# Attention scores from packed high and low parts instead of full float32 products

## The chip, the cores and the metric

The kernel runs on all eight cores of one Trainium2 chip. Each core has a matrix engine (TensorE, PE in the profile), VectorE (DVE), ScalarE (ACT), GpSimd (POOL) and a queue engine (SyncE, SP). The cores do not exchange data: each computes 128 of the 1,024 tokens. The metric is device microseconds of the slowest core; smaller is better.

## The reference, cut to what matters

One encoder block on 1,024 tokens of width 1,024 in float32:

```
u    = rmsnorm(h);  proj = u @ w_in              # attention q,k,v and the inputs of a gated recurrence
q, k = rmsnorm of each head's 64 columns          # 8 heads
s    = (q . k) / 8 + bias, masked to the window   # neighbourhood attention
o_na = softmax(s) @ v
o_hg = the recurrence, forward and backward
h    = h + concat(o_na, o_hg) @ w_out
h    = h + squared_relu(rmsnorm(h) @ w_up) @ w_down
```

The change concerns `q . k` alone, for 128 queries against a window of 576 keys, for each of the 8 heads.

## The kernel before, in words

**Products in two parts.** Nearly every product of the kernel is made from rounded parts. ACT copies a panel of weights (128x2048) into `w_hi` in the type fp32r (line 653), DVE subtracts it from the original into `w_lo` (line 557), and PE makes three products, high by high, low by high and high by low (lines 1311 to 1313). The scores are an exception: they are plain float32 products (line 1567).

**Order of the work.** PE walks through the list `UNITS`: first the gates and values of the recurrence (g4 to hv), then q, the heads' keys in eight units k0 to k7, ten units v0 to v9 of attention values, the output projection (wo) and the MLP (up, dn). Tables written by hand (`MEAN_AFTER`, `ATTENTION_AFTER`, `LEVELS_AFTER`, `HI_BEFORE`, `LO_BEFORE`) hang smaller steps behind units. Every engine runs through the same list in order and waits on semaphores, so a late step delays everything behind it on its engine.

**The path of a key.** A unit k gives 288 keys of a pair of heads: head 2p on rows 0 to 63, head 2p+1 on rows 64 to 127. DVE scales it into `qk_raw` (`qk_input`, line 1103). ACT squares it (line 806), PE takes the mean over a head's rows (`qk_mean`, line 1555, one unit later), ACT makes the inverse root (lines 668 and 669) and DVE multiplies root and weight in (`qk_result`, line 1116), into `kT`. Queries come by the same path as tq0 and tq1 into `q_pairs` (line 1113). `score(s)` then makes two products, one for each head of a pair, each on its own 64 rows; DVE adds bias and mask and takes the minimum (`mask_scores`, line 1134), ACT takes exponents, PE turns them (line 1583). The eight scores stand behind k5, k6 and v0 to v5.

**Beside it.** During k1 to k7, DVE also carries the seven levels of the recurrence inside the core's own tokens (`next_level`, lines 1083 to 1094) and the low parts of panels (line 557). PE's `level` n waits for DVE's level before. POOL has no work of its own, and ACT's own DMA queue carries the bias.

Of the kernel before, what the change touches and what calls it, by code (L numbers as in the profile page):

```python
# [26 lines left out]
P = 128  # L27
# [16 lines left out]
OTHERS = 896  # L44
# [14 lines left out]
C_ID, C_HM, C_DM, C_GN, C_MW, C_NW, C_QK, C_LB, C_SEL = 0, 128, 256, 384, 512, 520, 528, 530, 562  # L59
# [18 lines left out]
UNIT = {u: n for n, u in enumerate(UNITS)}  # L78
# [141 lines left out]
def hybrid_block(nc, w_first, panels, x_own, x_oth, x_win, x_rows, x_tok, consts, lev_masks, na_mask, na_bias, out):  # L220
    ctx = ExitStack()
    with ctx:
        def sem(name):
            return ctx.enter_context(nc.semaphore(name))
# [67 lines left out]
        pT_at = at[0]  # L292
        pT = place("pT", [P, NA_HEADS, 5, P])
        pT_end = at[0]
# [21 lines left out]

        w = [gates_at, gates_end]
        kT_at = w[0]
        kT = over("kT", [P, PAIRS, KEYS], w)
        bias_at = w[0]  # L320
        bias = over("bias", [P, 2, 2, KHALF], w)
        inverse_at = w[0]
        probs = over("probs", [P, 4, KEYS], w)
# [2 lines left out]
        qk_raw = [over("qk_raw0", [P, KHALF], w)]  # L326
        qk_sq = [over("qk_sq0", [P, KHALF], lower), over("qk_sq1", [P, KHALF], upper)]
        w = [v_at, v_end]
        v_win = over("v_win", [P, 5, 512], w)
        q_pairs = over("q_pairs", [P, PAIRS, P], w)  # L330
        qk_raw.append(over("qk_raw1", [P, KHALF], w))
        o_sq = over("o_sq", [P, 512], [near_at, near_end])
        hg_mix = over("hg_mix", [P, 512], [near_at + 2048, near_end])
        headsT = over("headsT", [P, PAIRS, P], [near_at + 4096, near_end])
# [121 lines left out]
        score_done, masked, exp_done, pT_done, pT_act, pT_dve, pv_done = (  # L456
            sem("score_done"), sem("masked"), sem("exp_done"), sem("pT_done"), sem("pT_act"), sem("pT_dve"), sem("pv_done"))
        inverse_done, inverse_spread, inverse_rows = sem("inverse_done"), sem("inverse_spread"), sem("inverse_rows")
        heads_done, min_ready = sem("heads_done"), sem("min_ready")
        g_clamped, g_sig = sem("g_clamped"), sem("g_sig")  # L460
        o_sq_done, o_sum_done, o_rs_done, hg_done = sem("o_sq_done"), sem("o_sum_done"), sem("o_rs_done"), sem("hg_done")
        mixT_hi, mixT_lo = sem("mixT_hi"), sem("mixT_lo")
# [36 lines left out]

        QK_UNITS = [u for u in range(len(UNITS)) if UNITS[u][0] in ("tq", "k")]  # L500

        def pair_ready(p):

            return QK_UNITS.index(UNIT[("k", 2 * p + 1)]) + 1


        ALL_K = (0, KT)
# [58 lines left out]
        @block.sync  # L566
        def _(sp):
            def load_panel(n):
                if BEFORE_IN_SLOT[n] is not None:
                    sp.wait_ge(*panel_freed(BEFORE_IN_SLOT[n]))  # L570
                elif SLOT[n] == BASE_SLOTS:
                    sp.wait_ge(proj_done, UNIT[("mT", 1)] + 1)
                elif SLOT[n] == BASE_SLOTS + 2:
                    sp.wait_ge(*panel_freed(PANEL_AT[("v", 1)]))
                elif SLOT[n] == BASE_SLOTS + LATE_SLOTS - 1:
                    sp.wait_ge(pv_done, PAIRS)
                sp.dma_start(w_raw[SLOT[n]][:, :], panels[n - FIRST_PANELS]).then_inc(w_load[SLOT[n]], 16)
# [24 lines left out]
            sp.dma_start(cst[:, 0:C_NW], consts[:, 0:C_NW]).then_inc(const_load, 16)  # L602
            load_panel(2)
            load_x(B_2)
            load_panel(3)
            load_x(B_1)
            load_panel(4)
            for t in ROW_TILES[0:3]:
                load_rows(t)
            sp.dma_start(lev_mask[:, :, :].rearrange("p n i -> p (n i)").bitcast(I32), lev_masks).then_inc(mask_load, 16)  # L610
            sp.dma_start(key_mask[:, :].bitcast(I32), na_mask).then_inc(mask_load, 16)
            for n in range(5, len(PANELS)):
                if n in ROWS_BEFORE:
                    load_rows(ROWS_BEFORE[n])
                if n == WINDOW_BEFORE:

                    sp.wait_ge(proj_done, UNIT[("hv", 5)] + 1)
                    load_x(B_WIN)
                    sp.wait_ge(proj_done, UNIT[("hv", 6)] + 1)
                    load_x(B_WIN + 1)  # L620
                if n == BIAS_BEFORE:
                    sp.wait_ge(part_done, 3)
                    for h in range(2):
                        sp.dma_start(bias[:, h, :, :], na_bias[:, 0:2, KHALF * h:KHALF * h + KHALF]).then_inc(bias_load[h], 16)
                if n == FIRST_FAR:
                    sp.wait_ge(*freed(UNIT[("k", 7)]))
                    sp.wait_ge(proj_done, UNIT[("o", 0)] + 1)
                    sp.dma_start(x_res[:, :], x_tok).then_inc(tok_load, 16)
                load_panel(n)
            for j, (c0, c1) in enumerate(OUT_PARTS):  # L630
                sp.wait_ge(out_ready, j + 1)
                sp.dma_start(out[:, c0:c1], h_tok[:, c0:c1]).then_inc(out_store, 16)
            sp.wait_ge(out_store, 16 * len(OUT_PARTS))

        @block.scalar
        def _(act):
# [177 lines left out]
            def next_bias(s):  # L814

                p, half = divmod(s, 2)
                if p + 1 < PAIRS:
                    act.wait_ge(masked, s + 1)
                    act.dma_start(bias[:, half, :, :], na_bias[:, 2 * p + 2:2 * p + 4, KHALF * half:KHALF * half + KHALF]
                                  ).then_inc(bias_load[half], 16)  # L820

            def score_exp(h):
                act.wait_ge(min_ready, h // 2 + 1)
                t = probs[:, h % 4, :]
                act.activation(t, t, ACT.Exp, scale=-1.0, bias=s_min[:, h:h + 1], accum_out=s_sum[:, h:h + 1]).then_inc(exp_done, 1)
# [20 lines left out]
            def heads_hi(g):  # L846
                act.wait_ge(heads_done, g + 1)
                act.activation(mixT[:, 0, 2 * g:2 * g + 2, :], headsT[:, 2 * g:2 * g + 2, :], ACT.Copy).then_inc(mixT_hi, 1)
# [29 lines left out]
            for u, (kind, i) in enumerate(UNITS):  # L878
# [3 lines left out]
                    panel_hi(m)  # L882
                if (kind, i) == ("wo", 0):
                    heads_hi(1)
                if u in GATE_UNITS:
                    gate(u)
                elif kind in ("oM", "om", "g1"):
# [82 lines left out]
        def _(dve):  # L970
# [135 lines left out]
            def qk_result(u):  # L1106
                kind, i = UNITS[u]
                j = QK_UNITS.index(u)
                dve.wait_ge(qk_rs_done, j + 1)
                if kind == "tq":  # L1110
                    dve.wait_ge(part_done, 3)
                    src, r = (t[j % 2][:, 0:256].rearrange("p (h t) -> p h t", h=2) for t in (qk_raw, qk_sq))
                    ins = dve.scalar_tensor_tensor(q_pairs[:, 2 * i:2 * i + 2, :], src, qw, r, ALU.mult, ALU.mult)
                else:
                    p, half = divmod(i, 2)
                    ins = dve.scalar_tensor_tensor(kT[:, p, KHALF * half:KHALF * half + KHALF], qk_raw[j % 2][:, :],  # L1116
                                                   cst[:, C_QK + 1:C_QK + 2], qk_sq[j % 2][:, :], ALU.mult, ALU.mult)
                ins.then_inc(qk_done, 1)

            def mask_bias(s):  # L1120

# [186 lines left out]
        def _(pe):  # L1308
# [248 lines left out]
            def score(s):  # L1557

                p, half = divmod(s, 2)
                pe.wait_ge(qk_done, pair_ready(p))  # L1560
                if s:
                    pe.wait_ge(masked, s)
                else:
                    pe.wait_ge(rs_done, 3)
                for x in range(2):
                    rows = slice(64 * x, 64 * x + 64)
                    ins = pe.matmul(wide[:, x, 0:KHALF], q_pairs[rows, p, :], kT[rows, p, KHALF * half:KHALF * half + KHALF],  # L1567
                                    start=True, stop=True)
                ins.then_inc(score_done, 1)

            def turn_probs(h, after):
# [236 lines left out]
```

## Time and profile before

| | before |
|---|---|
| runs, us | 338.6, 338.99, 380.3; median 338.99 |
| profiled execution, us | 339.15 |
| span of its slowest core, us | 337.4 (cores 334.9 to 337.4) |
| PE busy in the span | 331.5 us, 98% |
| DVE, ACT, POOL busy | 250.5 (74%), 231.6 (69%), 0.2 (0%) |
| granted TensorE clock | 0.999 to 1.000 on every core, the 2.4 GHz level |

The profile is one execution, read on the slowest core. "Busy" of PE is a modelled length and overlaps from one product to the next, so the pitch of products is read from the difference of two start times. A matrix product in float32 shows as two records: a score, two heads, is the group "x4". The chain of waits is followed back from the last instruction, at each step to what released it. What lies outside the span is 339.15 - 337.4 = 1.75 us.

### The profile page before, as it was taken

What the parts mean: (1) busy time and instruction counts of PE and PEld (TensorE: products, weight loads), DVE (VectorE), ACT (ScalarE), POOL (GpSimd) and SP (SyncE); (2) the same over time, 40 slices, a digit from 0 to 9 for tenths busy, and PEclk for the clock granted to TensorE, in tenths of its full rate; (3) what the DMA queues carried; (4) which work ended last, traced back from release to release, by engine and by line L of the source; (5) the groups of instructions that cost most, each with busy time, mean ns of one, the idle gap of its engine ahead of it and who ended that gap; (6) DMA issues with size and microseconds to landing.
All of it is one profiled execution on the core that took longest, in us unless ns stands there. A gap on an engine that the chain in (4) does not pass through costs nothing.

```text
span 337.4 us, 5998 instructions; the slowest of 8 cores (334.9 to 337.4 us)
## 1 busy us (share of the span) xinstructions
PE 331.5 (98%) x2406; PEld 303.9 (90%) x2406; DVE 250.5 (74%) x342; ACT 231.6 (69%) x354; POOL 0.2 (0%) x4
## 2 busy tenths in 40 slices
PE   8999999999999999999999999999999999999996
PEld 3788899999999999999888888999989898989884
DVE  3689977949960397589998677138789988797883
ACT  3998699989995965477317463475897767768760
POOL 0000000000000000000000000000000000000000
PEclk9999999999999999999999999999999999999999
DMA  7999926397737549914116248089999999999911
GB/s 171 316 329 336 327 75 187 106 266 195 217 124 214 201 119 264 300 33 154 71 35 180 55 97 283 2 220 322 346 333 344 320 353 332 333 338 331 343 79 62
DMA packets 14667, 73.48 MB, mean 218 GB/s; under 512 B 1648, under 2 KB 4208, under 8 KB 7344
## 3 DMA queue, kind: packets, MB, share of 16 engines
q1 hardware_dynamic: 12864, 71.30, 66.0%
q10 hardware_dynamic: 1776, 1.80, 2.0%
q8 instruction: 19, 0.31, 0.4%
q14 instruction: 8, 0.07, 0.1%
HBM read 72.57 MB, written 0.52 MB: 217 GB/s over the span
## 4 chain that ended last, share of the span: by engine, by line
PE 37%; DMA 6%; DVE 5%; issue 2%; ACT 1%; DVEq 0%; ACTq 0%
PE bank L1311 10%; PE bank L1313 10%; PE bank L1312 10%; DMA w_raw<-panels 6%; PE bank L1595 2%; DVE w_lo L557 1%; PE bank L1583 1%; PE wide L1567 1%; PE wide L1624 1%; DVE queries L1089 1%; DVE kT L1116 0%; DVE bias L1125 0%; DVE probs L1134 0%; PE bank L1404 0%; PE wide L1605 0%
## 5 line engine op out<-in xcount | busy, mean ns | idle before, releaser
L557 DVE TENSOR_TENSOR w_lo<-w_raw,w_hi 128x2048 fp32r<-128x2048 f32 x54 | 122.2, 2285 | 11.2 <-ACT w_hi L653 11.1
L653 ACT ACTIVATE w_hi<-w_raw 128x2048 fp32r<-128x2048 f32 x54 | 103.2, 1915 | 24.2 <-DMA w_raw<-panels 24.1
L1311 PE MATMUL bank<-w_hi,xg_hi 128*128 128x256 f32 x128 | 36.7, 287 | 0.0
L1311 PE MATMUL bank<-w_hi,uT 128*128 128x256 f32 x128 | 36.3, 283 | 0.0
L1313 PE MATMUL bank<-w_hi,xg_lo 128*128 128x256 f32 x128 | 36.2, 283 | 0.0
L1312 PE MATMUL bank<-w_lo,xg_hi 128*128 128x256 f32 x128 | 36.2, 283 | 0.0
L1313 PE MATMUL bank<-w_hi,uT 128*128 128x256 f32 x128 | 36.0, 281 | 0.0
L1312 PE MATMUL bank<-w_lo,uT 128*128 128x256 f32 x128 | 35.9, 281 | 0.0
L1311 PE MATMUL bank<-w_hi,aT 128*128 128x512 f32 x64 | 26.3, 411 | 0.0
L1313 PE MATMUL bank<-w_hi,aT 128*128 128x512 f32 x64 | 25.2, 394 | 0.0
L1312 PE MATMUL bank<-w_lo,aT 128*128 128x512 f32 x64 | 25.1, 392 | 0.0
L1312 PEld LDWEIGHTS bank<-w_lo,uT 128*128 128x128 f32 x128 | 24.1, 189 | 0.6
L1312 PEld LDWEIGHTS bank<-w_lo,xg_hi 128*128 128x128 f32 x128 | 24.6, 192 | 0.0
L1311 PEld LDWEIGHTS bank<-w_hi,xg_hi 128*128 128x128 f32 x128 | 24.5, 192 | 0.0
L1313 PEld LDWEIGHTS bank<-w_hi,xg_lo 128*128 128x128 f32 x128 | 24.5, 192 | 0.0
L1311 PEld LDWEIGHTS bank<-w_hi,uT 128*128 128x128 f32 x128 | 24.0, 188 | 0.5
L1313 PEld LDWEIGHTS bank<-w_hi,uT 128*128 128x128 f32 x128 | 24.1, 188 | 0.0
L1311 PE MATMUL bank<-w_hi,xw_hi 128*128 128x256 f32 (+1 forms) x80 | 23.6, 294 | 0.0
L1311 PE MATMUL bank<-w_hi,xo_hi 128*128 128x256 f32 x80 | 23.3, 291 | 0.0
L1313 PE MATMUL bank<-w_hi,xo_lo 128*128 128x256 f32 x80 | 22.6, 283 | 0.0
L1312 PE MATMUL bank<-w_lo,xo_hi 128*128 128x256 f32 x80 | 22.6, 283 | 0.0
L1312 PE MATMUL bank<-w_lo,xw_hi 128*128 128x256 f32 (+1 forms) x80 | 22.5, 282 | 0.0
(226 smaller groups left out, 806.2 us busy)
## 6 DMA issues: line engine op xcount, KB each, us to landing
w_raw<-panels SPq DMA_DIRECT2D x54, 1024.0 KB, 16.5
rows_in<-x_rows SPq DMA_DIRECT2D x7, 512.0 KB, 10.6
xw_raw<-x_win SPq DMA_DIRECT2D x2, 1152.0 KB, 6.6
bias<-na_bias ACTq DMA_DIRECT2D x6, 288.0 KB, 2.9
xg_raw<-x_oth SPq DMA_DIRECT2D x3, 512.0 KB, 12.4
wM_raw<-w_first SPq DMA_DIRECT2D x4, 256.0 KB, 7.4
xg_raw<-x_oth SPq DMA_DIRECT2D x4, 256.0 KB, 7.9
wM_raw<-w_first SPq DMA_DIRECT2D x2, 512.0 KB, 11.2
```

Of the source, the lines that this page charges most:

```text
L557: dve.tensor_tensor(w_lo[SLOT[n]][:, :], w_raw[SLOT[n]][:, :], w_hi[HI_SLOT[n]][:, :].bitcast(F32), ALU.subtract).then_inc(done, 1)
L653: act.activation(w_hi[HI_SLOT[n]][:, :], w_raw[SLOT[n]][:, :], ACT.Copy).then_inc(w_hi_done, 1)
L1089: dve.tensor_tensor(q, q, query_factor(n), ALU.mult).then_inc(lev_moved, 1)
L1311: pe.matmul(dst, a[0], b[0], start=first, stop=False)
L1312: pe.matmul(dst, a[0], b[1], start=False, stop=False)
L1313: return pe.matmul(dst, a[1], b[0], start=False, stop=last)
L1567: ins = pe.matmul(wide[:, x, 0:KHALF], q_pairs[rows, p, :], kT[rows, p, KHALF * half:KHALF * half + KHALF], start=True, stop=True)
L1583: ins = pe.transpose(dst, probs[:, h % 4, a:a + n], ident)
L1595: ins = pe.matmul(values_bank(p // 2)[64 * x:64 * x + 64, P * (p % 2):P * (p % 2) + P], v_win[0:n, t, 64 * h:64 * h + 64], pT[0:n, h, t, : ...
L1624: ins = pe.transpose(bank[6 + j % 2][:, P * x:P * x + P], a_tok[:, j % 2, P * x:P * x + P], ident)
```

## The change

- DVE's result for queries and keys goes into `qk_value` (two buffers, by unit) instead of `q_pairs` and `kT`. From the third result on, it waits for POOL's two subtractions of the unit two before.
- ACT makes the high parts in fp32r, one copy for each half of the rows: into `q_both` for queries, into `k_heads` for keys (64 rows each). They stand at the beginning of the unit after the mean's unit (`QK_HI_BEFORE`).
- POOL subtracts: into `q_low`, whose other 64 rows are zeroed once, and into `k_low`. Then it issues DMAs: the high part of the queries goes also to the other 64 rows of `q_both`, the low part of the keys to the other 64 rows of `k_heads`.
- A head's key tile then holds the high part on the head's rows and the low part on the other 64. PE makes two fp32r products for a head on all 128 rows, with `q_both` (high query by both key parts) and with `q_low` (low query by high key). It waits for POOL's subtractions and for both DMAs.
- Places in memory move: `k_heads` lies where `pT` is later, `qk_raw1` behind `rs_win`; `bias` keeps its place.

```diff
+        q_both = over("q_both", [P, NA_HEADS, P], w, F32R)
+        k_low = over("k_low", [P, 2, KHALF], w, F32R)
+        qk_value = over("qk_value", [P, 2, KHALF], w)
...
+        BOTH_ROWS = tuple((par, slice(64 * par, 64 * par + 64), slice(64 - 64 * par, 128 - 64 * par)) for par in range(2))
+        MEANS_IN = {QK_UNITS.index(w): u for u, w in MEAN_AFTER.items()}
+        MEANS_IN |= {QK_UNITS.index(UNIT[("k", i)]): u for u in ATTENTION_AFTER for what, i in ATTENTION_AFTER[u] if what == "mean"}
+        QK_HI_BEFORE = {u + 1: j for j, u in MEANS_IN.items()}
...
+        @block.gpsimd
+        def _(pool):
+            pool.wait_ge(part_done, 3)
+            pool.memset(q_low[:, :, :].bitcast(F32), 0.0).then_inc(q_low_zero, 1)
+            for j, u in enumerate(QK_UNITS):
+                kind, i = UNITS[u]
+                pool.wait_ge(qk_hi_done, 2 * j + 2)
+                if kind == "tq":
...
+                else:
+                    p, half = divmod(i, 2)
+                    cols = slice(KHALF * half, KHALF * half + KHALF)
+                    pool.wait_ge(qk_moved[j % 2], 32 * (j // 2))
+                    for par, rows, others in BOTH_ROWS:
+                        pool.tensor_tensor(k_low[rows, j % 2, :], qk_value[rows, j % 2, :], k_heads[rows, 2 * p + par, cols].bitcast(F32),
+                                           ALU.subtract).then_inc(qk_lo_done, 1)
+                    pool.wait_ge(qk_lo_done, 2 * j + 2)
+                    for par, rows, others in BOTH_ROWS:
+                        pool.dma_start(k_heads[others, 2 * p + par, cols], k_low[rows, j % 2, :]).then_inc(qk_moved[j % 2], 16)
...
+            def qk_hi(j):
+                kind, i = UNITS[QK_UNITS[j]]
+                act.wait_ge(qk_done, j + 1)
...
+                    for par, rows, others in BOTH_ROWS:
+                        act.activation(k_heads[rows, 2 * p + par, KHALF * half:KHALF * half + KHALF], qk_value[rows, j % 2, :],
+                                       ACT.Copy).then_inc(qk_hi_done, 1)
...
+                if u in QK_HI_BEFORE:
+                    qk_hi(QK_HI_BEFORE[u])
...
-                if kind == "tq":
-                    dve.wait_ge(part_done, 3)
-                    src, r = (t[j % 2][:, 0:256].rearrange("p (h t) -> p h t", h=2) for t in (qk_raw, qk_sq))
-                    ins = dve.scalar_tensor_tensor(q_pairs[:, 2 * i:2 * i + 2, :], src, qw, r, ALU.mult, ALU.mult)
...
+                if j >= 2:
+                    dve.wait_ge(qk_lo_done, 2 * j - 2)
+                n, weight = (256, qw[:, 0:1]) if kind == "tq" else (KHALF, cst[:, C_QK + 1:C_QK + 2])
+                dve.scalar_tensor_tensor(qk_value[:, j % 2, 0:n], qk_raw[j % 2][:, 0:n], weight, qk_sq[j % 2][:, 0:n],
+                                         ALU.mult, ALU.mult).then_inc(qk_done, 1)
...
-                pe.wait_ge(qk_done, pair_ready(p))
+                for i in range(2):
+                    pe.wait_ge(qk_moved[i], 32 * (p + 2))
+                pe.wait_ge(qk_lo_done, 2 * (2 * p + 4))
...
-                    rows = slice(64 * x, 64 * x + 64)
-                    ins = pe.matmul(wide[:, x, 0:KHALF], q_pairs[rows, p, :], kT[rows, p, KHALF * half:KHALF * half + KHALF],
-                                    start=True, stop=True)
+                    h, cols = 2 * p + x, slice(KHALF * half, KHALF * half + KHALF)
+                    pe.matmul(wide[:, x, 0:KHALF], q_both[:, h, :], k_heads[:, h, cols], start=True, stop=False)
+                    ins = pe.matmul(wide[:, x, 0:KHALF], q_low[:, h, :], k_heads[:, h, cols], start=False, stop=True)
```

On **PE**, at the score behind v4 (seventh of eight; `cst,probs` is the turn of exponents, `w_hi,xw_hi` the next unit's products), the order before is

```order
L1583 MATMUL bank<-cst,probs 128x128 x4
L1583 MATMUL bank<-cst,probs 64x128
L1567 MATMUL wide<-kT,q_pairs 128x288 x2
L1404 MATMUL bank<-own_v,scores 128x128
```

and now

```order
L1635 MATMUL bank<-cst,probs 128x128 x4
L1635 MATMUL bank<-cst,probs 64x128
L1619 MATMUL wide<-k_heads,q_both 128x288
L1620 MATMUL wide<-k_heads,q_low 128x288
L1619 MATMUL wide<-k_heads,q_both 128x288
L1620 MATMUL wide<-k_heads,q_low 128x288
```

Two products on half the rows have become four on all rows; what stands around them is the same, here and at the other seven.

On **ACT**, around the recurrence's queries (`h_q`), from unit thq1 to k1, the order before is

```order
L709 ACTIVATE rs_win<-wide 128x64
L801 ACTIVATE h_q<-bank 128x256
L806 ACTIVATE qk_sq_117<-qk_raw_116 128x288
L668 ACTIVATE qk_sq_118<-bank,eps_col 128x256
L669 ACTIVATE qk_sq_118<-qk_sq_118 128x256
L806 ACTIVATE qk_sq_118<-qk_raw_121 128x288
L668 ACTIVATE qk_sq_117<-bank,eps_col 128x288
L669 ACTIVATE qk_sq_117<-qk_sq_117 128x288
L653 ACTIVATE w_hi_145<-w_raw_134 128x2048
L834 ACTIVATE g_out<-bank,rs_col 128x256
```

and now

```order
L748 ACTIVATE rs_win<-wide 128x64
L866 ACTIVATE q_both<-qk_value 64x2x128 x2
L840 ACTIVATE h_q<-bank 128x256
L845 ACTIVATE qk_sq_119<-qk_raw_118 128x288
L707 ACTIVATE qk_sq_120<-bank,eps_col 128x256
L708 ACTIVATE qk_sq_120<-qk_sq_120 128x256
L866 ACTIVATE q_both<-qk_value 64x2x128 x2
L845 ACTIVATE qk_sq_120<-qk_raw_123 128x288
L707 ACTIVATE qk_sq_119<-bank,eps_col 128x288
L708 ACTIVATE qk_sq_119<-qk_sq_119 128x288
L692 ACTIVATE w_hi_148<-w_raw_137 128x2048
L871 ACTIVATE k_heads<-qk_value 64x288 x2
```

Two copies have come ahead of `h_q`, two ahead of the square of k1, and two ahead of `g_out`; the same happens once in each of the seven units that follow.

On **POOL**, which had only the start of the program, this has come (the first row of the zeroing, the first query unit and the first two key units; six more key units like these follow):

```order
L650 MEMSET q_low 128x1024
L659 TENSOR_TENSOR q_low<-qk_value,q_both 64x2x128 x2
L662 DMA q_both<-q_both 64x2x128 x2
...
L668 TENSOR_TENSOR k_low<-qk_value,k_heads 64x288 x2
L672 DMA k_heads<-k_low 64x288 x2
L668 TENSOR_TENSOR k_low<-qk_value,k_heads 64x288 x2
L672 DMA k_heads<-k_low 64x288 x2
```

In all POOL has 20 subtractions and 20 DMAs, four of each for queries and sixteen for keys. DVE has as many instructions as before, in the same order.

## Rows read from the trace of the kernel before

**Rows 1.** Windows: length, busy us (count) of PE, PEld, DVE, ACT, POOL; clock, DMA.
```profile
145.00:166.00 21.00, 21.00 (x160) 20.58 (x161) 20.04 (x37) 12.77 (x19) 0.00 (x0) 1.00 0.28 101
166.00:182.00 16.00, 15.80 (x114) 13.46 (x112) 15.52 (x35) 6.61 (x14) 0.00 (x0) 1.00 0.28 87
182.00:214.00 32.00, 31.80 (x267) 27.86 (x268) 19.70 (x49) 16.03 (x33) 0.00 (x0) 1.00 0.45 129
```

**Rows 2.** Chain of waits, 164.8 to 182.2: start us, us, what.
```profile
164.78 2.20 DVE w_lo L557
...
179.27 2.16 DVE w_lo L557
181.43 0.43 DVE kT L1116
181.86 0.20 DVE pT L1144
182.07 0.14 issue
182.20 0.72 PE bank L1555 x2
```

**Rows 3.** Timeline of PE around the score behind v2: start us, us, instruction.
```profile
189.94 0.71 PE L1583 MATMUL bank<-cst,probs 128*128 128x128 f32 x5
190.58 0.76 PE L1567 MATMUL wide<-kT,q_pairs 64*128 64x288 f32 x4
191.26 0.39 PE L1311 MATMUL bank<-w_hi,xw_hi 128*128 128x256 f32 x1
191.49 0.28 PE L1312 MATMUL bank<-w_lo,xw_hi 128*128 128x256 f32 x1
```

**Rows 4.** Timeline of PE at a turn that no score follows.
```profile
212.68 0.77 PE L1583 MATMUL bank<-cst,probs 128*128 128x128 f32 x5
213.20 0.36 PE L1311 MATMUL bank<-w_hi,xw_hi 128*128 128x256 f32 x1
213.40 0.28 PE L1312 MATMUL bank<-w_lo,xw_hi 128*128 128x256 f32 x1
```

**Rows 5.** Timeline of PE inside k2: two fp32r products of 288 columns.
```profile
151.11 0.29 PE L1311 MATMUL bank<-xw_hi,w_hi 128*128 128x288 f32 x1
151.24 0.30 PE L1312 MATMUL bank<-xw_lo,w_hi 128*128 128x288 f32 x1
```

**Rows 6.** Timeline of ACT, 139 to 144.
```profile
139.16 0.38 ACT L801 ACTIVATE h_q<-bank 128x256 f32<-128x256 f32 x1
143.52 0.44 ACT L806 ACTIVATE qk_sq<-qk_raw 128x288 f32<-128x288 f32 x1 [3.99 <-DVE qk_raw L1103]
143.87 0.46 ACT L668 ACTIVATE qk_sq<-bank,eps_col 128x256 f32<-128x256 f32 x1
```

**Rows 7.** Timeline of DVE: the queries' results, and the recurrence's first step.
```profile
138.56 0.49 DVE L1113 SCALAR_TENSOR_TENSOR q_pairs<-qk_raw,cst,qk_sq 128x256 f32<-128x256 f32 x1 [3.38 <-ACT qk_sq L669]
139.57 1.23 DVE L1072 TENSOR_TENSOR queries<-forget,h_q 128x1024 f32<-128x1024 f32 x1
144.81 0.48 DVE L1113 SCALAR_TENSOR_TENSOR q_pairs<-qk_raw,cst,qk_sq 128x256 f32<-128x256 f32 x1 [1.32 <-ACT qk_sq L669]
156.53 0.52 DVE L1116 SCALAR_TENSOR_TENSOR kT<-qk_raw,cst,qk_sq 128x288 f32<-128x288 f32 x1
```

**Rows 8.** Groups of DVE, 144.5 to 182.1, shapes apart: busy us, mean ns, idle before.
```profile
L1094 DVE COPY_PREDICATED scores<-lev_mask,bank 128x512 f32<-128x512 uint8 x7 | 5.2, 743 | 0.2
L1116 DVE SCALAR_TENSOR_TENSOR kT<-qk_raw,cst,qk_sq 128x288 f32<-128x288 f32 x7 | 3.6, 508 | 0.0
L1103 DVE TENSOR_TENSOR qk_raw<-bank,rs_win 128x288 f32<-128x288 f32 x7 | 3.2, 455 | 0.3
L1125 DVE SCALAR_TENSOR_TENSOR bias<-key_mask,bias 128x576 f32<-128x576 uint8 x3 | 2.3, 752 | 0.0
L1084 DVE TENSOR_TENSOR near_keys<-near_keys,decay 128x256 f32<-128x256 f32 x5 | 2.1, 425 | 0.2
L1085 DVE COPY near_keys<-far_keys 128x256 f32<-128x256 f32 x6 | 1.8, 295 | 0.2
```

**Rows 9.** DMA issues: KB of one, median us from issue to landing.
```profile
bias<-na_bias ACTq DMA_DIRECT2D x6, 288.0 KB, 2.9
```

**Rows 10.** Timeline of PE at the first score (behind k5).
```profile
166.68 0.76 PE L1567 MATMUL wide<-kT,q_pairs 64*128 64x288 f32 x4
```

More of the change, by code:

```diff
@@ L318, in hybrid_block @@
         kT_at = w[0]
-        kT = over("kT", [P, PAIRS, KEYS], w)
-        bias_at = w[0]
+        q_both = over("q_both", [P, NA_HEADS, P], w, F32R)
+        k_low = over("k_low", [P, 2, KHALF], w, F32R)
+        qk_value = over("qk_value", [P, 2, KHALF], w)
+        bias_at = w[0] = kT_at + 4 * PAIRS * KEYS
         bias = over("bias", [P, 2, 2, KHALF], w)
@@ L329, in hybrid_block @@
         v_win = over("v_win", [P, 5, 512], w)
-        q_pairs = over("q_pairs", [P, PAIRS, P], w)
-        qk_raw.append(over("qk_raw1", [P, KHALF], w))
+        q_low = over("q_low", [P, NA_HEADS, P], w, F32R)
+        qk_raw.append(over("qk_raw1", [P, KHALF], [rs_at + 4 * KEYS, rs_at + 4 * OTHERS]))
+        k_heads = over("k_heads", [P, NA_HEADS, 5 * P], [pT_at, pT_end], F32R)
         o_sq = over("o_sq", [P, 512], [near_at, near_end])
@@ L458, in hybrid_block @@
         inverse_done, inverse_spread, inverse_rows = sem("inverse_done"), sem("inverse_spread"), sem("inverse_rows")
-        heads_done, min_ready = sem("heads_done"), sem("min_ready")
+        heads_done, min_ready, q_low_zero = sem("heads_done"), sem("min_ready"), sem("q_low_zero")
+        qk_hi_done, qk_lo_done, qk_moved = sem("qk_hi_done"), sem("qk_lo_done"), [sem(f"qk_moved{i}") for i in range(2)]
         g_clamped, g_sig = sem("g_clamped"), sem("g_sig")
@@ L500, in hybrid_block, with own_heads @@
         QK_UNITS = [u for u in range(len(UNITS)) if UNITS[u][0] in ("tq", "k")]
-        def pair_ready(p):
-            return QK_UNITS.index(UNIT[("k", 2 * p + 1)]) + 1
+        BOTH_ROWS = tuple((par, slice(64 * par, 64 * par + 64), slice(64 - 64 * par, 128 - 64 * par)) for par in range(2))
+        MEANS_IN = {QK_UNITS.index(w): u for u, w in MEAN_AFTER.items()}
+        MEANS_IN |= {QK_UNITS.index(UNIT[("k", i)]): u for u in ATTENTION_AFTER for what, i in ATTENTION_AFTER[u] if what == "mean"}
+        QK_HI_BEFORE = {u + 1: j for j, u in MEANS_IN.items()}
+        assert len(QK_HI_BEFORE) == len(QK_UNITS)
+        def own_heads(j):
+            i = UNITS[QK_UNITS[j]][1]
+            for par, rows, others in BOTH_ROWS:
+                yield par, slice(4 * i + par, 4 * i + par + 3, 2), rows, others
         ALL_K = (0, KT)
@@ L633, in _ @@
             sp.wait_ge(out_store, 16 * len(OUT_PARTS))
+        @block.gpsimd
[6 more added lines that the diff above has]
+                if kind == "tq":
+                    if j == 0:
+                        pool.wait_ge(q_low_zero, 1)
+                    for par, heads, rows, others in own_heads(j):
+                        value = qk_value[rows, j % 2, 0:256].rearrange("p (h t) -> p h t", h=2)
+                        pool.tensor_tensor(q_low[rows, heads, :], value, q_both[rows, heads, :].bitcast(F32),
+                                           ALU.subtract).then_inc(qk_lo_done, 1)
+                    for par, heads, rows, others in own_heads(j):
+                        pool.dma_start(q_both[others, heads, :], q_both[rows, heads, :]).then_inc(qk_moved[j % 2], 16)
+                else:
[4 more added lines that the diff above has]
+                        pool.tensor_tensor(k_low[rows, j % 2, :], qk_value[rows, j % 2, :], k_heads[rows, 2 * p + par, cols].bitcast(F32),
+                                           ALU.subtract).then_inc(qk_lo_done, 1)
+                    pool.wait_ge(qk_lo_done, 2 * j + 2)
+                    for par, rows, others in BOTH_ROWS:
+                        pool.dma_start(k_heads[others, 2 * p + par, cols], k_low[rows, j % 2, :]).then_inc(qk_moved[j % 2], 16)
         @block.scalar
@@ L820, in next_bias @@
                                   ).then_inc(bias_load[half], 16)
+            def qk_hi(j):
+                kind, i = UNITS[QK_UNITS[j]]
+                act.wait_ge(qk_done, j + 1)
+                if kind == "tq":
+                    for par, heads, rows, others in own_heads(j):
+                        act.activation(q_both[rows, heads, :], qk_value[rows, j % 2, 0:256].rearrange("p (h t) -> p h t", h=2),
+                                       ACT.Copy).then_inc(qk_hi_done, 1)
+                else:
+                    p, half = divmod(i, 2)
+                    for par, rows, others in BOTH_ROWS:
+                        act.activation(k_heads[rows, 2 * p + par, KHALF * half:KHALF * half + KHALF], qk_value[rows, j % 2, :],
+                                       ACT.Copy).then_inc(qk_hi_done, 1)
             def score_exp(h):
@@ L1109, in qk_result @@
                 dve.wait_ge(qk_rs_done, j + 1)
-                if kind == "tq":
-                    dve.wait_ge(part_done, 3)
-                    src, r = (t[j % 2][:, 0:256].rearrange("p (h t) -> p h t", h=2) for t in (qk_raw, qk_sq))
-                    ins = dve.scalar_tensor_tensor(q_pairs[:, 2 * i:2 * i + 2, :], src, qw, r, ALU.mult, ALU.mult)
[L1114 to L1118, printed above, removed]
+                if j >= 2:
[3 more added lines that the diff above has]
+                                         ALU.mult, ALU.mult).then_inc(qk_done, 1)
             def mask_bias(s):
```

## The prediction

> **What bounds the kernel now.** The first part of the profile's page says that PE is busy for 98% of the span, which would make every product of PE worth its time. Whether that holds where the scores stand is read from the windows, stage by stage [rows 1]. From 145 to 166 us, DVE is busy 20.04 of 21.00 us, from 166 to 182 us 15.52 of 16.00. Both engines are full there, and one of them only looks so. The chain of waits tells which [rows 2]: from 164.78 us it runs through DVE, low parts of panels, recurrence, keys, and passes to PE at 182.20 only, behind DVE's copy of the turned exponents. PE's mean of k7 waited for that copy. So up to 182.2 us, work on DVE sets the end, and it has no slack left; from there it is PE, with DVE busy 19.70 of 32.00 us [rows 1]. The eight scores are split by this line: three of them (behind k5, k6 and v0) stand before it, five behind it. POOL is idle throughout, ACT has 8.2 us free in the first stretch and 9.4 us in the second [rows 1].
>
> **The products.** From the start of a turn of exponents to the second product behind the score, 191.49 - 189.94 = 1.55 us [rows 3]. Where no score follows a turn it is 213.40 - 212.68 = 0.72 us [rows 4]. A score costs 0.83 us, the change between kinds of product included. The change puts four fp32r products of 288 columns on all rows in its place; two such follow each other by 151.24 - 151.11 = 0.13 us [rows 5], four take 0.52 us, and the first of them pays what the first product behind the turn pays now. That saves 0.3 us a score. Five stand where PE sets the end: **-1.5 us**. The three before 182.2 us only make PE wait longer for DVE, and are worth nothing. The bounds are 0, should the change of weights inside a score cost what the halves cost, and 8 x 0.3 = 2.4 us, should DVE not hold PE.
>
> **ACT's copies.** A step of 288 columns takes ACT 143.87 - 143.52 = 0.35 us [rows 6], so two copies take 0.7 us, on half the rows as on all. The first two stand ahead of `h_q`. The queries' result they need is done at 138.56 + 0.49 = 139.05 us [rows 7], so they start on time, and `h_q` goes from 139.16 [rows 6] to 139.86 us. DVE's product with `h_q` started at 139.57 [rows 7], right when `h_q` was ready, and now starts 0.7 us later. Behind it on DVE are queued the low part of a panel and the scaling of k0; ACT's square of k0 waits for that scaling (3.99 us idle, released by DVE [rows 6]), the root of tq1 is queued behind the square, and DVE waited 1.32 us for that root [rows 7]. The idle time absorbs nothing, since it waits for a step that is itself late. With the result of tq1 at 144.81 us DVE's full stretch begins: **+0.7 us**. The later copies, two for each unit, are 0.7 us in a unit of some 5.4 us (seven keys' results in 37.6 us [rows 8]), and lie in ACT's free 8.2 and 9.4 us. Lost cover would cost up to 0.7 us once per unit, as each copy stands ahead of the next square.
>
> **POOL's subtractions beside DVE.** This is the term that decides, and the trace of before shows no POOL work of this kind. First the length of one. DVE multiplies two tensors of 128x288 from SBUF in 0.51 us (line 1116 [rows 8]); POOL will not be faster, so this is the lower bound. At half of DVE's pace it would be DVE's time for 576 columns, 0.75 us (line 1125 [rows 8]). No row is nearer; I take the middle, 0.63 us. Then what it costs DVE: nothing if both engines read at once, the whole length if one waits for the other. The rows lean to the second. DVE copies 256 columns of one SBUF tensor in 0.295 us and needs 0.425 us where it reads two (lines 1085 and 1084 [rows 8]): with two tensors, reading sets DVE's pace, so there is no reading left over that a second engine could have for nothing if both go through the same way.
> A POOL subtraction begins about 0.8 us behind DVE's result, when DVE is in the recurrence's steps. Before 182.2 us there are 16 of them (two queries' and six keys' units). Not every step of DVE reads two tensors from SBUF: masked copies and scalings (L1094 and L1103, 8.4 of 35.6 us busy) take one from PSUM, so the share held is between three quarters and all, and I take 0.85. 16 x 0.63 x 0.85 = **+8.6 us**. Bounds: 0 (no hold), 16 x 0.51 x 0.75 = 6.1, 16 x 0.75 = 12.0 us. A gain for DVE is excluded: it has as many instructions as before.
> The Trainium skill, "SBUF — State Buffer", section Who interferes with whom, says that a DVE instruction with two SBUF inputs and a GpSimd instruction that reads SBUF take the same read interface, as an exclusive lock. No run here shows it yet; by it every two-tensor step of DVE waits out a subtraction that has begun, and the sum is the one above or nearer to its upper bound.
> "GPSIMD Engine Reference" of the Trainium skill, section Performance versus the Vector engine, gives 4,497 ns for a sum of 2,048 columns; an estimate in proportion from that page is 0.63 us for 288, and the sum by it would be the same.
>
> **The added waits.** DVE's result of a unit waits for POOL's subtractions of the unit two before; queued behind it are the next scaling and the recurrence. Those subtractions were due one whole unit earlier, so the wait costs nothing as long as POOL needs less than a unit for two subtractions (1.3 us) and two DMA issues. PE's score waits for the DMAs. The tightest is the first: k1's result ends at 156.53 + 0.52 = 157.05 us [rows 7], copies 0.7, subtractions 1.3, and two transfers one after the other at 2.9 us each (the bias, 288 KB, four times the 72 KB here [rows 9]) land at 164.9 us, and the score stood at 166.68 us [rows 10]. It is covered by 1.8 us, and DVE's delay adds to the cover. All DMAs of POOL are 20 of 64 to 72 KB, beside a DMA share of 0.28 in this stretch [rows 1]. Memory that moved costs nothing: `k_heads` is overwritten by exponents that exist only after the pair's scores.
>
> **Sum.** 339.15 + 8.6 + 0.7 - 1.5 = 346.95 us against the profiled execution, which was 0.16 us above the median: **346.8 us**. Behind 182.2 us the chain is PE's and passes a delay on.
>
> **Rivals.**
> *No hold.* POOL and DVE read side by side. For it: both have worked on SBUF all along beside PE and ACT, and no row shows one engine's read slowing another's. Against it: the pair of rows on one and two tensors. It gives 339.15 + 0.7 - 1.5 - 0.16 = 338.2 us, not slower than before; it decides as soon as a subtraction holds DVE by less than 0.05 us (0.8 / 16).
> *Late transfers.* POOL falls behind its unit (two subtractions, two issues, each with its own wait), DVE's result stands behind `qk_lo_done`, and PE's first score behind the DMAs. If a unit on POOL is 1 us longer than on DVE, the eight key units add 8 us, with or without a hold: 346 us alone, 355 us with the hold. For it: DVE has no slack. Against it: POOL's work in a unit is 1.3 us and two issues, of some 5.4 us.
> *The products are not cheaper* (they pay a change of weights each that rows 5 do not show), and DVE is held: 346.8 + 1.5 = 348.3 us.
> *All scores gain and nothing is held*, ACT's copies lying in idle time: 339.0 - 2.4 = 336.6 us. Against it speaks the chain [rows 2].
>
> **How the numbers follow.** The hold has a chance of 0.60 (with dear products 0.05 of it), no hold 0.30, late transfers 0.07, all gain 0.03. The hold's own range is 339.0 + 6.1 + 0.7 - 1.5 = 344.3 to 339.0 + 12.0 + 0.7 = 351.7 us. A measurement of this kernel tells 2% from no change, so slower means above 345.8 us: some three quarters of the hold's chance, 0.46, and late transfers, 0.07, make 0.53. Within 2% are the rest of the hold and the two last-named gains, 0.46; faster by over 2% (332.2 us) has no mechanism, 0.01. The range that leaves out no more than 2 in 10 takes in the case without a hold at its lower side: 338.0 to 351.5 us.
>
> **What would show it.** In the profile after: subtractions on POOL of 0.5 to 0.75 us each; DVE's low parts (2.2 us) or the recurrence's two-tensor steps (0.425 us) with longer means while counts are equal, 7 to 12 us in sum before the mean of k7; that mean some 9 us later than 182.2 us; PE idle before it, released by DVE; the score's four products in 0.5 to 0.6 us. The prediction is wrong if DVE's means stand where they were, if POOL's subtraction is above 1 us, or if PE waits for a DMA at a score.

## The result and the profile after

The changed kernel's ten runs have a median of 352.23 us (344.48 to 360.97), ten of the kernel before beside them one of 357.13 us; both medians mix executions in which the cores of a die showed a lower granted clock with undisturbed ones, and the undisturbed ones alone give after/before = 1.0185, with a 95% interval of 1.0154 to 1.0217. On 338.99 us that is 345.3 us, inside the range that was given (338.0 to 351.5), while the mixed median lies above it. The change makes the kernel slower by 5.2 to 7.4 us. The profiled execution took 344.99 us, against 339.15.

The page of after, its first lines (span; busy us of each engine, its share of the span, instructions):

```profile
span 342.8 us, 6084 instructions; the slowest of 8 cores (339.2 to 342.8 us)
PE 329.3 (96%) x2406; PEld 305.4 (89%) x2406; DVE 257.2 (75%) x342; ACT 240.0 (70%) x374; POOL 34.5 (10%) x45
```

DVE has become busier by 6.7 us, with as many instructions as before. The windows of after, with the columns of [rows 1]:

```profile
145.00:166.00 21.00, 18.61 (x139) 17.78 (x138) 18.82 (x33) 16.35 (x28) 10.03 (x13) 1.00 0.39 119
166.00:182.00 16.00, 13.47 (x98) 12.59 (x98) 15.52 (x28) 5.33 (x13) 8.44 (x11) 1.00 0.20 43
182.00:214.00 32.00, 30.18 (x254) 28.68 (x253) 24.86 (x52) 19.34 (x40) 11.23 (x14) 1.00 0.56 162
```

In [rows 1] PE seemed full up to 182 us; now it is busy 18.61 of 21 and 13.47 of 16 us, and DVE does 61 instructions in the two stretches where it did 72. The third column from the right is the granted clock: 1.00 throughout, the 2.4 GHz level, so the loss is not one of clock. DVE's groups of after from 138.5 us to the mean of k7 (busy us, mean ns | idle before), to be read against [rows 8]:

```profile
L569 DVE TENSOR_TENSOR w_lo<-w_raw,w_hi 128x2048 fp32r<-128x2048 f32 x4 | 9.8, 2450 | 0.0
L1148 DVE COPY_PREDICATED scores<-lev_mask,bank 128x512 f32<-128x512 uint8 x7 | 5.2, 740 | 0.2
L1157 DVE TENSOR_TENSOR qk_raw<-bank,rs_win 128x288 f32<-128x288 f32 x8 | 3.6, 454 | 0.3
L1138 DVE TENSOR_TENSOR near_keys<-near_keys,decay 128x256 f32<-128x256 f32 x5 | 2.8, 556 | 0.2
L1139 DVE COPY near_keys<-far_keys 128x256 f32<-128x256 f32 x6 | 2.3, 379 | 0.2
```

Two tensors of 128x256 from SBUF take 556 ns on the mean instead of 425, the copy 379 instead of 295. What takes a tensor from PSUM has not moved: the masked copy 740 (743), the scaling of the keys 454 (455).

The chain of after at the same place as [rows 2]:

```profile
185.41 2.52 DVE w_lo L569
187.93 0.47 DVE qk_value L1167
188.39 0.43 issue
188.82 0.28 DVE pT L1194
189.11 0.14 issue
189.25 0.72 PE bank L1605 x2
```

The same steps lead to the same product, but PE's mean of k7 starts at 189.25 instead of 182.20 us. Cores differ in this by 2 to 3 us within one execution, so the table gives medians over cores. The third column counts from DVE's first result of the queries, ahead of which, in after, only POOL's zeroing of `q_low` is new; on nearly all cores of a kernel it agrees within 0.1 us. "Behind it" is the span less the start of the mean, the part in which PE sets the end. The last column is the sum by which DVE's steps from 138.5 us up to that mean are longer than the same steps of before, paired one by one on one core, and the number of steps that differ by over 0.05 us.

| kernel | mean of k7 starts, us | from the first query's result to it, us | behind it, us | span, us (largest) | DVE's steps longer by, us |
|---|---|---|---|---|---|
| before | 181.2 | 43.6 | 154.4 | 335.7 (337.4) | - |
| after | 187.6 | 50.6 | 153.0 | 340.8 (342.8) | 6.1, in 14 steps |
| e1_zero_low | 182.8 | 45.2 | 153.6 | 336.5 (338.4) | 0.1 |
| e2_copy_low | 183.7 | 46.0 | 153.4 | 337.3 (338.6) | 1.2, in 9 steps |
| e3_no_dma | 188.0 | 50.7 | 153.0 | 341.2 (342.7) | 6.1, in 14 steps |
| e4_products_only | 181.5 | 43.7 | 153.3 | 334.9 (336.3) | 0.0 |
| e5_low_on_dve | 188.8 | 51.2 | 153.7 | 342.6 (345.2) | 0.1, and 7.0 of its own |
| e6_halves | 183.8 | 46.4 | 153.8 | 337.6 (339.0) | 2.5, in 7 steps |
| e7_late_pairs | 181.7 | 43.7 | 153.8 | 335.6 (336.3) | 0.1 |

So the change loses 6.4 us ahead of that product and gains 1.3 behind it. Counted from the first query's result the loss is 7.0 us; that result itself came 0.65 us earlier in this execution of after.

### The profile page after: what moved, and what is told of

Read it like the earlier page. It is cut to its first block, busy times and chain, and to the rows that moved or that the text cites. A ratio compares the mean times of both kernels' runs of the same rounds, so it can differ in the third digit from the quotient of the medians.

```text
span 342.8 us, 6084 instructions; the slowest of 8 cores (339.2 to 342.8 us)
## 1 busy us (share of the span) xinstructions
PE 329.3 (96%) x2406; PEld 305.4 (89%) x2406; DVE 257.2 (75%) x342; ACT 240.0 (70%) x374; POOL 34.5 (10%) x45
## 4 chain that ended last, share of the span: by engine, by line
PE 35%; DMA 6%; DVE 5%; issue 2%; ACT 1%; POOL 1%; ACTq 0%; DVEq 0%
PE bank L1361 10%; PE bank L1363 9%; PE bank L1362 9%; DMA w_raw<-panels 6%; PE bank L1647 2%; DVE w_lo L569 1%; PE bank L1635 1%; PE wide L1676 1%; DVE probs L1184 1%; POOL k_low L668 1%; DVE bias L1175 1%; DVE qk_value L1167 0%; DVE queries L1143 0%; DVE near_keys L1138 0%; PE wide L1619 0%
```

## The experiments

The theory: POOL's subtractions and DVE's steps that read SBUF wait for each other. The rivals: the added waits and ACT's copies make the loss; the DMAs make it; or it is merely one more engine on the data.

**POOL writes zeros instead of subtracting (e1).** Copies, waits and DMAs stay, POOL reads nothing. It leaves the low parts out.

```diff
-                        pool.tensor_tensor(k_low[rows, j % 2, :], qk_value[rows, j % 2, :], k_heads[rows, 2 * p + par, cols].bitcast(F32),
-                                           ALU.subtract).then_inc(qk_lo_done, 1)
+                        pool.memset(k_low[rows, j % 2, :].bitcast(F32), 0.0).then_inc(qk_lo_done, 1)
```

(the same for `q_low`)

> POOL zeroes the low parts (it writes the same places, and reads nothing) instead of subtracting; copies, waits and DMAs stay. The scores miss both low-part terms. Theory (a POOL instruction that reads SBUF and a DVE step with two SBUF tensors wait for each other): DVE's steps return to their lengths of before, about 6 us come back, the mean of k7 starts near 183 us (182.2 and some 0.9 us for ACT's first copies), profiled time near 338.5 us. Rival 1 (ACT's copies and the added waits delay DVE): the mean of k7 stays near 189 us, time near 345 us. Rival 2 (POOL's DMAs and their descriptors hold DVE): as rival 1.

It took 340.6 us in its one run, against 339.12 for before on the same chip; near 338.5 was expected. Groups of DVE of this kernel, 138.5 us to the mean of k7:

```profile
L569 DVE TENSOR_TENSOR w_lo<-w_raw,w_hi 128x2048 fp32r<-128x2048 f32 x4 | 9.1, 2284 | 0.0
L1141 DVE TENSOR_TENSOR queries<-queries,decay 128x512 f32<-128x512 f32 x6 | 4.1, 690 | 0.2
L1136 DVE TENSOR_TENSOR near_keys<-near_keys,decay 128x256 f32<-128x256 f32 x5 | 2.1, 424 | 0.2
```

All means are those of before again (2,282, 690 and 425 ns), 0.1 us in sum is left of 6.1. So neither waits nor DMAs nor the copies lengthen DVE's steps. POOL was not idle here: its zeroings of keys took 335 ns each and cost DVE nothing. The mean of k7 still comes 1.6 us later than in before. Of this, 0.9 us is the late `h_q` (read below), and 0.5 us has come at the result of k1, where DVE waits for ACT's root:

```profile
157.90 0.52 DVE L1165 SCALAR_TENSOR_TENSOR qk_value<-qk_raw,cst,qk_sq 128x288 f32<-128x288 f32 x1 [0.43 <-ACT qk_sq L706]
```

In before DVE did not wait there; in after it comes 2.6 us late itself, and the wait is hidden.

**POOL copies instead of subtracting (e2).** It reads one tensor instead of two; the low parts hold the value itself.

```diff
-                        pool.tensor_tensor(k_low[rows, j % 2, :], qk_value[rows, j % 2, :], k_heads[rows, 2 * p + par, cols].bitcast(F32),
-                                           ALU.subtract).then_inc(qk_lo_done, 1)
+                        pool.tensor_copy(k_low[rows, j % 2, :], qk_value[rows, j % 2, :]).then_inc(qk_lo_done, 1)
```

> POOL copies the value (one SBUF tensor read) instead of subtracting (two read). The low parts are wrong. Theory, if any read of POOL counts: a hold shorter than with two tensors, mean of k7 at 185 to 188 us, time 341 to 344 us. If only two reads together count: mean of k7 near 183 us, time near 338.5 us. Rivals 1 and 2: 189 us and 345 us.

Read on cores 2 to 7, at a granted clock of 0.999 to 1.000; no time of the whole program is compared. POOL and DVE on core 4:

```profile
L667 POOL CAST k_low<-qk_value 64x288 fp32r<-64x288 f32 x16 | 12.3, 768 | 19.8 <-ACT k_heads L869 19.1
L1136 DVE TENSOR_TENSOR near_keys<-near_keys,decay 128x256 f32<-128x256 f32 x5 | 2.2, 449 | 0.2
```

A copy holds DVE too, but by 1.2 us in sum over nine steps, a fifth of what the subtractions cost. The mean of k7 is at 183.7, under the 185 to 188 us expected. The copy's mean of 768 ns contains its own waits for DVE; where DVE is not in its way it takes 0.42 us (one pair, from the timeline of POOL):

```profile
162.61 0.91 POOL L667 CAST k_low<-qk_value 64x288 fp32r<-64x288 f32 x2
```

So a copy is half as long as a subtraction (0.8 us, below) and costs a fifth; e6 shows why the loss shrinks faster than the length.

**No DMAs (e3).** Subtractions stay, the transfers and the waits for them go; the other 64 rows are zeroed early, so that part of the products is missing.

```diff
-                    for par, rows, others in BOTH_ROWS:
-                        pool.dma_start(k_heads[others, 2 * p + par, cols], k_low[rows, j % 2, :]).then_inc(qk_moved[j % 2], 16)
...
-                for i in range(2):
-                    pe.wait_ge(qk_moved[i], 32 * (p + 2))
```

> The subtractions stay, POOL's 20 DMAs and the waits on them are gone (the other 64 rows are zeroed once ahead, so the low part of the keys is left out of the scores). Theory: nothing changes, mean of k7 near 189 us, time 344.5 to 345.5 us. Rival 2: mean of k7 near 183 us, time near 339 us.

344.46 us, the mean of k7 at 188.0, the same 14 steps of DVE longer by the same 6.1 us (`queries<-queries,decay` 853 ns, after 852). The twenty DMAs and every wait for them cost nothing that can be seen. The rival of late transfers falls with it.

**The products alone (e4).** Packed products on zeroed operands, no copies, subtractions or DMAs: the scores are left out.

```diff
-            for j, u in enumerate(QK_UNITS):
-                kind, i = UNITS[u]
-                pool.wait_ge(qk_hi_done, 2 * j + 2)
...
-                if u in QK_HI_BEFORE:
-                    qk_hi(QK_HI_BEFORE[u])
...
-                if j >= 2:
-                    dve.wait_ge(qk_lo_done, 2 * j - 2)
```

> Only the packed products: operands are zeroed once ahead; no copies of ACT, no subtractions, no DMAs, no added waits (the scores are zero, bias and mask alone remain). Theory: DVE as before, mean of k7 near 182.2 us, and five scores behind it save 1.5 us or a little more: 337.3 to 337.7 us. If DVE's stretch did not hold PE before 182.2 us, all eight would count: 336.6 us.

338.13 us against 339.12; 337.3 to 337.7 was expected. The mean of k7 stands where it stood (181.5 against 181.2), and behind it the span is 1.1 us shorter. The three scores ahead of that product give nothing, as the line drawn through [rows 2] said; the five behind it give 1.1 us, less than the 1.5 forecast.

**The subtractions on DVE (e5).** The low parts are DVE's own work, one unit later; POOL only issues DMAs.

```diff
+            def qk_lo(j):
+                kind, i = UNITS[QK_UNITS[j]]
+                dve.wait_ge(qk_hi_done, 2 * j + 2)
...
+                        dve.tensor_tensor(k_low[rows, j % 2, :], qk_value[rows, j % 2, :], k_heads[rows, 2 * p + par, cols].bitcast(F32),
+                                          ALU.subtract).then_inc(qk_lo_done, 1)
...
+                if j:
+                    qk_lo(j - 1)
```

> The same subtractions on DVE, each unit's two ahead of the next unit's result; POOL only issues the DMAs. Theory: no hold (6.2 us back), but 18 subtractions of 0.40 to 0.50 us on DVE ahead of the mean of k7, 7 to 9 us: the mean at 190 to 192 us, time 346 to 348 us. Rival 1 (the added order costs the 6 us): they come on top, mean at 196 us, time 352 us.

347.02 us. Groups of DVE of this kernel up to its mean of k7:

```profile
L1163 DVE TENSOR_TENSOR k_low<-qk_value,k_heads 64x288 fp32r<-64x288 f32 x12 | 5.3, 444 | 0.2
L1127 DVE TENSOR_TENSOR near_keys<-near_keys,decay 128x256 f32<-128x256 f32 x5 | 2.1, 425 | 0.2
L1156 DVE TENSOR_TENSOR q_low<-qk_value,q_both 64x256 fp32r<-64x256 f32 x4 | 1.6, 411 | 0.1
```

DVE's other steps are back at their lengths, and 12 x 0.444 + 4 x 0.411 = 7.0 us of its own have come. The mean of k7 is at 188.8 us (190 to 192 was expected, with 18 subtractions ahead of it instead of 16), 1.2 us later than with the subtractions on POOL. POOL, which held DVE for 6.1 us, was thus only a little better than DVE doing the work itself.

**Half the subtractions (e6).** Both parts stay on the head's own 64 rows. One copy and one subtraction on all 128 rows serve both heads of a unit, no DMA, and a score is three fp32r products a head on 64 rows.

```diff
+                pool.wait_ge(qk_hi_done, j + 1)
+                value, hi, lo = parts(j)
+                pool.tensor_tensor(lo, value, hi.bitcast(F32), ALU.subtract).then_inc(qk_lo_done, 1)
...
+                for n, (a, b) in enumerate(((0, 0), (0, 1), (1, 0))):
+                    for x in range(2):
+                        rows = slice(64 * x, 64 * x + 64)
+                        ins = pe.matmul(wide[:, x, 0:KHALF], q_parts[rows, a, p, :], k_parts[rows, 2 * p + b, cols],
+                                        start=n == 0, stop=n == 2)
```

> High and low parts stay on the heads' own 64 rows: one copy of 128 rows on ACT and one subtraction of 128 rows on POOL for each unit (half as many), no DMA; a head's score is three fp32r products on its 64 rows. Theory: the hold halves to 3.1 us, ACT's first copy costs 0.45 us, the mean of k7 at 185.5 to 186.5 us; scores cost 0.4 to 0.6 us instead of 0.83, so 1 to 2 us come back behind it: 341 to 342 us. Rival (a hold of the length of a DMA chain or of the copies): unchanged 345 us.

The ratio to before is 1.0072 (1.0055 to 1.0090), median 340.96 us. Behind the mean of k7 only 0.6 us is gained where 1 to 2 were expected; e7 shows why. Eight subtractions instead of sixteen lengthen DVE's steps by 2.5 instead of 6.1 us. With one subtraction at a time the hold can be read instruction by instruction. Timeline of POOL of this kernel (start us, us, instruction [idle before, released by]):

```profile
160.11 1.00 POOL L653 TENSOR_TENSOR k_parts<-qk_value,k_parts 128x288 fp32r<-128x288 f32 x1 [5.46 <-ACT k_parts L845]
163.38 0.81 POOL L653 TENSOR_TENSOR k_parts<-qk_value,k_parts 128x288 fp32r<-128x288 f32 x1 [2.27 <-ACT k_parts L845]
167.71 2.31 POOL L653 TENSOR_TENSOR k_parts<-qk_value,k_parts 128x288 fp32r<-128x288 f32 x1 [3.52 <-ACT k_parts L845]
181.37 0.90 POOL L653 TENSOR_TENSOR k_parts<-qk_value,k_parts 128x288 fp32r<-128x288 f32 x1 [4.71 <-ACT k_parts L845]
```

and DVE beside it:

```profile
160.02 0.43 DVE L1113 TENSOR_TENSOR far_keys<-near_keys,decay 128x256 f32<-128x256 f32 x1
160.48 1.18 DVE L1116 TENSOR_TENSOR queries<-queries,decay 128x512 f32<-128x512 f32 x1
163.54 0.93 DVE L1111 TENSOR_TENSOR near_keys<-near_keys,decay 128x256 f32<-128x256 f32 x1
169.65 0.43 DVE L1110 TENSOR_TENSOR decay<-decay 128x32 f32<-128x32 f32 x1
181.63 0.75 DVE L1121 COPY_PREDICATED scores<-lev_mask,bank 128x512 f32<-128x512 uint8 x1
```

At 160.48 DVE starts a step that takes 0.69 us alone; POOL's subtraction is recorded as ending at 161.11. The step is longer by 0.49 us, so its own work began 160.97, 0.14 us ahead of that end. At 163.54 it is the same (0.43 us alone, 0.50 more: 164.04, the subtraction's end is 164.19), and at 169.65 (0.18 us alone, 0.25 more: 169.90 against 170.02). So it is in all seven lengthened steps: the added time ends 0.12 to 0.15 us ahead of the subtraction's recorded end. A step between SBUF tensors that starts while POOL subtracts waits out the rest of that subtraction.

In after it is the same on the profiled core: 13 of its 14 lengthened steps end their added time 0.12 to 0.14 us ahead of the end of a subtraction, one 0.20. This is also why a shorter POOL instruction costs less than in proportion: DVE's step begins some way into it, and only the rest counts. And it tells reading from shortness in e1: on each core three of DVE's steps began inside a zeroing so that, by the same rest, they would have waited 0.10 to 0.14 us; they were longer by 0.01 us at most.

The masked copy at 181.63, with one tensor from PSUM, runs beside a subtraction and keeps its 0.75 us. And POOL waits as well: the subtraction of 167.71 starts while DVE makes the low part of a panel (167.07 to 169.36) and takes 2.31 us instead of 0.81.

**Only the late scores (e7).** The kernel before, with e6's halves for pairs 2 and 3 alone (four scores, all behind the mean of k7); POOL's five subtractions wait until DVE's long stretch is over.

```diff
+            pool.wait_ge(qk_done, 9)
+            for n, j in enumerate(PARTED):
+                pool.wait_ge(qk_hi_done, n + 1)
+                value, hi, lo = parts(j)
+                pool.tensor_tensor(lo, value, hi.bitcast(F32), ALU.subtract).then_inc(qk_lo_done, 1)
...
+                if p >= 2:
+                    pe.wait_ge(qk_lo_done, s - 2)
```

> The kernel before, with parts on the heads' own rows for the last two pairs only (four scores, all behind the line where DVE sets the end), DVE untouched, POOL's five subtractions only after k6's result. Theory: no hold in DVE's full stretch, the mean of k7 at 182 to 182.5 us, four scores save 0.2 to 0.4 us each: 337.4 to 338.2 us, faster than both kernels by 0.2 to 0.5% against the kernel before. If the subtractions hold what PE waits for behind the line too: 339 us or more.

The ratio to before is 0.9984 (0.9973 to 0.9995), median 338.05 against 338.43 us: faster than before by 0.5 us (0.2 to 0.9). DVE's steps keep their lengths, the mean of k7 its place, and behind it 0.6 us is gained. Timeline of PE of this kernel at a late score, the one behind v3:

```profile
194.59 0.71 PE L1623 MATMUL bank<-cst,probs 128*128 128x128 f32 x5
195.23 0.66 PE L1602 MATMUL wide<-k_parts,q_parts 64*128 64x288 f32 x6
195.82 0.33 PE L1342 MATMUL bank<-w_hi,xw_hi 128*64 128x256 f32 x1
195.99 0.28 PE L1343 MATMUL bank<-w_lo,xw_hi 128*64 128x256 f32 x1
```

and of before at the same score:

```profile
194.25 0.71 PE L1583 MATMUL bank<-cst,probs 128*128 128x128 f32 x5
194.88 0.76 PE L1567 MATMUL wide<-kT,q_pairs 64*128 64x288 f32 x4
195.57 0.33 PE L1311 MATMUL bank<-w_hi,xw_hi 128*64 128x256 f32 x1
195.74 0.28 PE L1312 MATMUL bank<-w_lo,xw_hi 128*64 128x256 f32 x1
```

From the turn to the second product behind the score it is 195.99 - 194.59 = 1.40 us against 195.74 - 194.25 = 1.49. Six products on half the rows save 0.09 us here and 0.09 to 0.10 at the other three, 0.4 us in four. The measured 0.5 us agrees within its interval. It is a third of what a packed score saves; there are six products instead of four.

## Why the prediction was right in its direction and wrong in its sizes

**What bounds the kernel: as predicted.** The loss ahead of the mean of k7 reached the end of the program, and the three scores ahead of it gave nothing (e4). In after, PE waited 0.91 us for DVE's `pT` ahead of that product, in before 0.28.

**The products: as predicted for one score.** Timeline of PE of after at a score behind the mean of k7:

```profile
196.91 0.77 PE L1635 MATMUL bank<-cst,probs 128*128 128x128 f32 x5
197.43 0.38 PE L1619 MATMUL wide<-k_heads,q_both 128*128 128x288 f32 x1
197.65 0.29 PE L1620 MATMUL wide<-k_heads,q_low 128*128 128x288 f32 x1
...
198.04 0.28 PE L1361 MATMUL bank<-w_hi,xw_hi 128*128 128x256 f32 x1
198.16 0.28 PE L1362 MATMUL bank<-w_lo,xw_hi 128*128 128x256 f32 x1
```

198.16 - 196.91 = 1.25 us against 1.55 [rows 3]: 0.30 us a score, four products in some 0.5 us, as worked out; the five behind the mean of k7 save 0.29 to 0.36 each, 1.6 us together. The span behind that mean is shorter by 1.3 us (medians), 1.6 on the two profiled cores; -1.5 was forecast. With the same products it was shorter by 1.3 in e3 and 1.1 in e4, but only 0.8 in e1 and 0.6 in e5, where DVE's own subtractions for the late keys also lie there; what took the rest was not followed.

**ACT's copies: right step at `h_q`, size a little low; the later ones not free.** Timeline of ACT of after, to be read against [rows 6]:

```profile
139.21 0.84 ACT L866 ACTIVATE q_both<-qk_value 64x256 fp32r<-64x256 f32 x2
140.08 0.38 ACT L840 ACTIVATE h_q<-bank 128x256 f32<-128x256 f32 x1
```

Two copies hold `h_q` up by 0.92 us, not 0.7: 0.42 us each instead of 0.35. DVE's product with `h_q` starts at 140.49 instead of 139.57 [rows 7], 0.9 us later as the chain of steps said. That the later copies lie in ACT's free time holds in after only because DVE is late too: without the hold (e1) DVE waited for ACT's root of k1 and lost another 0.5 us, so the rival without a hold would have come out above its 338.2 us.

**POOL's subtractions: the step that failed, in both of its factors.** The length was put at 0.63 us, with 0.75 as the upper bound, and a subtraction above 1 us was named as a sign that the prediction is wrong. The mean did come out above it, though only with POOL's own waits in it. The group of POOL in after:

```profile
L668 POOL TENSOR_TENSOR k_low<-qk_value,k_heads 64x288 fp32r<-64x288 f32 x16 | 18.2, 1140 | 17.3 <-ACT k_heads L871 16.7
```

and its timeline, pair by pair:

```profile
154.14 2.81 POOL L668 TENSOR_TENSOR k_low<-qk_value,k_heads 64x288 fp32r<-64x288 f32 x2 [3.29 <-ACT k_heads L871]
165.79 1.68 POOL L668 TENSOR_TENSOR k_low<-qk_value,k_heads 64x288 fp32r<-64x288 f32 x2 [0.18 <-ACT k_heads L871]
167.77 1.06 POOL L672 DMA_DIRECT2D k_heads<-k_low  x2 [0.29 <-POOL k_low L668]
184.97 3.62 POOL L668 TENSOR_TENSOR k_low<-qk_value,k_heads 64x288 fp32r<-64x288 f32 x2 [2.14 <-ACT k_heads L871]
```

The shortest pairs take 1.68 us, 0.84 each with the gap between them; longer ones contain POOL's own wait for DVE (at 184.97 a low part of a panel is on DVE from 185.41 on). The upper bound was called half of DVE's pace and taken as DVE's time for twice the columns, 0.75 us, though that is only one and a half times DVE's 0.51 us for 288 [rows 8]. Against the 0.444 us that DVE needs for this very subtraction (e5), POOL takes 1.9 times as long. The pace of one half was about right; the way from it to a length was not.

The share held was put at 0.85. Measured, it is 6.1 / (16 x 0.84) = 0.46. The working counted each subtraction's whole length as lost where DVE reads SBUF. But DVE loses only what is left of a subtraction when its next step starts; the part beside the step already running, and beside a step with a tensor from PSUM, is free, and where DVE came first POOL waited. Of the 14 steps that grew, ten grew by 0.42 to 0.66 us and four by 0.22 to 0.27, none by 0.84. The two errors have opposite signs and cancel in part, which is luck: 8.6 forecast, 6.1 measured. That this equals the lower bound of the text is chance as well, since that bound was made from a shorter subtraction and a larger share. With 0.9 + 6.1 the mean of k7 is 7.0 us later; from the first query's result to it, 50.6 - 43.6 = 7.0 us were measured, 9 forecast.

The Trainium skill, "SBUF — State Buffer", section Who interferes with whom, makes the shared read interface an exclusive lock, not a split of bandwidth. The trace agrees where it could be tested: in e6 seven of seven steps waited to 0.12 to 0.15 us before the subtraction's end, and zeroings, which read nothing, held nobody (e1). The estimate from "GPSIMD Engine Reference" of the Trainium skill, section Performance versus the Vector engine (0.63 us in proportion), is under the measured 0.8 us.

**The waits and DMAs: as predicted.** No product of a score waited for a transfer of POOL's queue, and without any DMA nothing changed (e3). Two issues took 1.06 us; subtractions and issues of a unit 2.7 us when undisturbed, up to 5 us at 184.97, of the unit's 5.4: the cover was thinner than 1.3 us for two subtractions had made it, but it held.

**The sum.** 339.15 + 0.9 + 6.1 - 1.6 = 344.6 us by the measured terms; the profiled execution took 344.99, the rest being time outside the span (344.99 - 342.8 = 2.2 against 1.75 us). The forecast of 346.8 was 1.5 us above the 345.3 us of the comparison; the hold alone was put 2.5 us too high, and the smaller misses of the copies and of the time outside the span took some of it back, again by luck. The slowdown was called, by its mechanism and at its place; its size lies at the border of 2%. The rival without a hold (338.2 us) fell with after's own means on DVE and with e1, that of late transfers with e3, dear products with the 0.30 us a score, and the gain of all scores with e4.

## What to carry to other kernels

An idle engine is not a free one: before work is put on POOL, look whether DVE reads SBUF at the same time in a stretch where DVE sets the end, and count as lost what is left of POOL's instruction when DVE's next step begins. Here that was about half of the subtractions' length (0.46 in after, 0.39 in e6) and a fifth of the copies' (e2), so neither none of it nor all. Look for the place as well as the price: the same kind of work behind the last product that waits for DVE cost nothing that shows here, and made the only version with full scores that beat before. And take a length for POOL from a row on the same shape, or bound it well above DVE's: halving the rows saved nothing (0.8 us on 64 rows as on 128), and joining two halves into one instruction took the hold from 6.1 to 2.5 us.

## What the hardware showed that was not expected

- Not only steps with two SBUF tensors are held. DVE's copy of one SBUF tensor (128x256) took 0.80 instead of 0.29 us once beside a subtraction, and a step on one tensor and a constant (128x512, `k_both`) 0.68 instead of 0.41 us.
- The hold is mutual: POOL's pair of subtractions took 1.68 us undisturbed and 3.62 us around DVE's low part of a panel, which itself grew from 2.27 to 2.52 us.
- POOL's subtraction takes 0.84 us on 64x288 (half of a pair of 1.68) and 0.81 us on 128x288; its copy with a change of type takes 0.42 us on 64x288 when DVE is not in its way (0.77 on the mean with its waits) and cost DVE a fifth as much; its zeroing of 64x288 took 0.34 us and cost DVE nothing.
- ACT's copy into fp32r takes 0.42 us on 64x256 elements.
